# A 128 x 128 product-key table on one core: candidates of the choice cut from 256 to 64, and the first rows of the second products made earlier

## The edit

The diff is whole. (1) Of the 16 x 16 sums of two sorted lists only those are formed that can be among the sixteen largest: the sum of places a and b needs (a+1)(b+1) at most 16, and four rectangles (`SUMS`) cover these with 64 sums. A position p among 64 is turned into its two places by arithmetic (`dve_sides`), where before a shift and a mask did it. (2) The loads of stored rows 0 to 2 are issued by GpSimd after pair 59 instead of after pair 63; VectorE gates the rows of pair 0 ahead of its splits of pair 62, ScalarE copies their high part after the activation of pair 62, and VectorE makes the low part ahead of its splits of pair 63. Pair 1 and later pairs keep their order.

```diff
--- before.py
+++ after.py
@@ -289,6 +289,7 @@
 
 CHOICE = 17
 SCATTER, SCATTERED = 18, 58
+ROUND = 8388608.0
 
 
 def groups(p):
@@ -2503,6 +2504,10 @@
 
 
 class Peer:
+
+
+    SUMS = [(0, 1, 16), (1, 4, 8), (4, 8, 4), (8, 16, 1)]
+
     def __init__(self, S, layer):
         self.S, self.layer = S, layer
         aux = S.aux_views(S_AUX)
@@ -2519,6 +2524,7 @@
         self.PB = R.get(8, 16)
         self.PAf = R.get(8, 16)
         self.PBf = R.get(8, 16)
+        self.PPf = R.get(8, 16)
         self.oh = R.get(8, 16, 16)
         self.sel = [R.get(3, 128) for _ in range(2)]
         self.gs = R.get(16)
@@ -2613,22 +2619,28 @@
                     self.act_places(act, t)
             for t0 in groups(p):
                 self.act_scatter(act, t0)
+            if p == 62:
+                self.act_high(act, 0)
         for p, i in steps(64, 2):
             if p == 0:
-                h = self.hs[i % 2]
-                act.wait_ge(S.vdone, "p.hg", n, i)
-                if i >= 2:
-                    act.wait_ge(S.product, "p.down", n, i - 2)
                 if i == 1:
                     for k in range(2):
                         act.wait_ge(S.load(f"spill{n}_{k}"), "spill", 62 + k)
-                act.cp(h[:, 0:512], self.hb[i % 3], ("p.hh", n, i))
+                if i:
+                    self.act_high(act, i)
             else:
                 act.fed(2)
         if n == 0:
             act.wait_ge(S.product, "rows", self.norm_out)
             act.wait_ge(S.vdone, "p.hl", n, 63)
             act.load("aux_s1", S.aux[:, 0:places(S_AUX)[1]], S.dram["s_aux"][1])
+
+    def act_high(self, act, i):
+        S, n = self.S, self.layer
+        act.wait_ge(S.vdone, "p.hg", n, i)
+        if i >= 2:
+            act.wait_ge(S.product, "p.down", n, i - 2)
+        act.cp(self.hs[i % 2][:, 0:512], self.hb[i % 3], ("p.hh", n, i))
 
     def act_early(self, act, i):
         S, n = self.S, self.layer
@@ -2681,19 +2693,29 @@
         for p in range(64):
             for t0 in groups(p):
                 self.dve_scatter(dve, t0)
+            if p == 62:
+                self.dve_gated(dve, 0)
+            elif p == 63:
+                self.dve_low(dve, 0)
             dve.fed(2)
         for k, i in steps(64, 3):
-            if k == 0:
-                r3 = self.hb[i % 3].rearrange("p (i t) -> p i t", i=2)
-                dve.wait_ge(S.load(f"back{n}_{i % 3}"), "back", i)
-                dve.wait_ge(S.acted, "p.G", n, 252)
-                dve.tt(r3, r3, self.Gt[:, :, 2 * i:2 * i + 2].rearrange("p t i -> p i t"), ALU.mult, ("p.hg", n, i))
-            elif k == 1:
-                h = self.hs[i % 2]
-                dve.wait_ge(S.acted, "p.hh", n, i)
-                dve.tt(h[:, 512:1024], self.hb[i % 3], h[:, 0:512].bitcast(F32), ALU.subtract, ("p.hl", n, i))
-            else:
+            if k == 2:
                 dve.fed(2)
+            elif i:
+                (self.dve_gated, self.dve_low)[k](dve, i)
+
+    def dve_gated(self, dve, i):
+        S, n = self.S, self.layer
+        r3 = self.hb[i % 3].rearrange("p (i t) -> p i t", i=2)
+        dve.wait_ge(S.load(f"back{n}_{i % 3}"), "back", i)
+        dve.wait_ge(S.acted, "p.G", n, 252)
+        dve.tt(r3, r3, self.Gt[:, :, 2 * i:2 * i + 2].rearrange("p t i -> p i t"), ALU.mult, ("p.hg", n, i))
+
+    def dve_low(self, dve, i):
+        S, n = self.S, self.layer
+        h = self.hs[i % 2]
+        dve.wait_ge(S.acted, "p.hh", n, i)
+        dve.tt(h[:, 512:1024], self.hb[i % 3], h[:, 0:512].bitcast(F32), ALU.subtract, ("p.hl", n, i))
 
     def dve_tops(self, dve, t, i0):
         S, n = self.S, self.layer
@@ -2723,17 +2745,17 @@
         iota16 = S.C["iota"][:, 0:16]
         VV, II, IIf, SC, PP, oh, sel, gs = self.VV[t], self.II[t], self.IIf, self.SC, self.PP, self.oh, self.sel[t], self.gs
         dve.cp(IIf, II.bitcast(U32))
-        cand = self.Sc[t].rearrange("p (h s) n -> p h (s n)", s=2)
+        cand = self.Sc[t].rearrange("p (h s) n -> p h (s n)", s=2)[:, :, 0:64]
         v4 = VV.rearrange("p (h s) k -> p h s k", s=2)
         i4 = IIf.rearrange("p (h s) k -> p h s k", s=2)
-        c4 = cand.rearrange("p h (a b) -> p h a b", a=16)
-        dve.tt(c4, bc(v4[:, :, 0, :], 3, 16), bc(v4[:, :, 1, :], 2, 16), ALU.add)
+        at = 0
+        for a0, a1, width in self.SUMS:
+            w = (a1 - a0) * width
+            dve.tt(cand[:, :, at:at + w].rearrange("p h (a b) -> p h a b", b=width), bc(v4[:, :, 0, a0:a1], 3, width),
+                   bc(v4[:, :, 1, 0:width], 2, a1 - a0), ALU.add)
+            at += w
         self.top16(dve, [(cand[:, h, :], SC[:, h, :], PP[:, h, :]) for h in range(8)])
-        pu = PP.bitcast(U32)
-        dve.ts(self.PA.bitcast(U32), pu, 4, None, ALU.logical_shift_right, ALU.bypass)
-        dve.ts(self.PB.bitcast(U32), pu, 15, None, ALU.bitwise_and, ALU.bypass)
-        dve.cp(self.PAf, self.PA.bitcast(U32))
-        dve.cp(self.PBf, self.PB.bitcast(U32))
+        self.dve_sides(dve)
         for side, pf in ((0, self.PAf), (1, self.PBf)):
             i16 = bass.AP(iota16.tensor, iota16.offset, [list(iota16.ap[0]), [0, 8], [0, 16], [1, 16]])
             dve.tt(oh, bc(pf, 3, 16), i16, ALU.is_equal)
@@ -2741,6 +2763,24 @@
             dve.rsum(sel[:, side, :].rearrange("p (h k) -> p h k", h=8), oh)
         g3 = sel[:, 2, :].rearrange("p (h k) -> p h k", h=8)
         dve.tt(g3, SC, bc(SC[:, :, 0], 2, 16), ALU.subtract, ("p.g", n, t))
+
+    def dve_sides(self, dve):
+
+
+        p, a, b, x, y = self.PPf, self.PAf, self.PBf, self.PA, self.PB
+        dve.cp(p, self.PP.bitcast(U32))
+        dve.ts(x, p, 1.0 / 8.0, -1.4375, ALU.mult, ALU.add)
+        dve.ts(y, p, 1.0 / 4.0, -6.4375, ALU.mult, ALU.add)
+        dve.tt(x, x, y, ALU.max)
+        dve.stt(x, p, -48.4375, x, ALU.add, ALU.max)
+        dve.ts(x, x, 0.0, ROUND, ALU.max, ALU.add)
+        dve.ts(a, x, -ROUND, None, ALU.add, ALU.bypass)
+        dve.ts(x, a, 8.0, 8.0, ALU.mult, ALU.add)
+        dve.ts(y, a, 4.0, 24.0, ALU.mult, ALU.add)
+        dve.tt(x, x, y, ALU.min)
+        dve.stt(x, a, 16.0, x, ALU.mult, ALU.min)
+        dve.stt(x, a, 48.0, x, ALU.add, ALU.min)
+        dve.tt(b, p, x, ALU.subtract)
 
     def dve_gates(self, dve, t):
         S, n, gs = self.S, self.layer, self.gs
@@ -2773,15 +2813,22 @@
             for t0 in groups(p):
                 self.pool_scatter(pool, t0)
             pool.fed(2)
-        for i in range(64):
-            pool.wait_ge(S.load(f"spill{n}_{i % 2}"), "spill", i)
-            if i >= 3:
-                pool.wait_ge(S.vdone, "p.hl", n, i - 3)
-            else:
-                pool.wait_ge(S.acted, "p.G", n, 252)
-            ring = S.load(f"back{n}_{i % 3}")
-            pool.eng.dma_start(self.hb[i % 3], S.spill.ap()[n, i, :, :]).then_inc(ring.sem, ring.step(("back", i)))
+            if p == 59:
+                for i in range(3):
+                    self.pool_back(pool, i)
+        for i in range(3, 64):
+            self.pool_back(pool, i)
         pool.fed(128)
+
+    def pool_back(self, pool, i):
+        S, n = self.S, self.layer
+        pool.wait_ge(S.load(f"spill{n}_{i % 2}"), "spill", i)
+        if i >= 3:
+            pool.wait_ge(S.vdone, "p.hl", n, i - 3)
+        else:
+            pool.wait_ge(S.acted, "p.G", n, 252)
+        ring = S.load(f"back{n}_{i % 3}")
+        pool.eng.dma_start(self.hb[i % 3], S.spill.ap()[n, i, :, :]).then_inc(ring.sem, ring.step(("back", i)))
 
     def pool_scatter(self, pool, t0):
         S, n = self.S, self.layer
```

## The program it belongs to

```python
def _peer(x, wq, k1, k2, u_tab, v_tab):
    q = (xt @ wq).reshape(T, PEER_HEADS, 2, PEER_DQ_HALF)
    s1 = jnp.einsum('thd,nd->thn', q[:, :, 0], k1)
    s2 = jnp.einsum('thd,nd->thn', q[:, :, 1], k2)
    v1, i1 = lax.top_k(s1, PEER_TOPK)
    v2, i2 = lax.top_k(s2, PEER_TOPK)
    cand = (v1[..., :, None] + v2[..., None, :]).reshape(T, PEER_HEADS, PEER_TOPK * PEER_TOPK)
    cidx = (i1[..., :, None] * PEER_NKEYS + i2[..., None, :]).reshape(T, PEER_HEADS, PEER_TOPK * PEER_TOPK)
    sc, pos = lax.top_k(cand, PEER_TOPK)
    eidx = jnp.take_along_axis(cidx, pos, axis=-1).reshape(T, PEER_HK)
    gate = jax.nn.softmax(sc.astype(jnp.float32), axis=-1).astype(x.dtype).reshape(T, PEER_HK)
...
    def expert_block(args):
        xb, ib, gb = args
        ub = jnp.take(u_tab, ib, axis=0)
        act = jax.nn.gelu(jnp.einsum('td,tkd->tk', xb, ub), approximate=False)
        vb = jnp.take(v_tab, ib, axis=0)
        return jnp.einsum('tk,tkd->td', gb * act, vb)
...
def second_block(x, ...):
    h = _layer_norm(x, ln_in_g, ln_in_b)
    for l in range(DEPTH):
        mix = _mixer(h, w_in[l], ...)
        h = _layer_norm(ALPHA * h + mix, ln1_g[l], ln1_b[l])
        ffn = _peer(h, peer_wq[l], peer_k1[l], peer_k2[l], peer_u[l], peer_v[l])
        h = _layer_norm(ALPHA * h + ffn, ln2_g[l], ln2_b[l])
    return h
```

## Where the time went without the edit

| | us |
|---|---|
| median of 3 runs (3181.29 to 3190.84) | 3184.43 |
| the profiled execution: time, span | 3184.03, 3182.2 |
| busy: PE, DVE, ACT, POOL | 2995.9, 2227.2, 1847.8, 1116.0 |
| PE waiting for POOL's splits (L523), first layer (1385 to 1835 us) | 9.1 in 7 waits |
| the same, second layer (2380 to 2825 us) | 7.3 in 6 waits |

### Profiler output for the unedited kernel

The page is one execution under the profiler, slowest core; times in us unless marked ns, Lnnn a source line. Parts: engine busy times, 40 slices in busy tenths (PEclk is TensorE's granted clock), DMA queues, the critical chain, the costliest instruction groups (busy, mean ns, idle before and its releaser), DMA issues.

```text
span 3182.2 us, 48321 instructions
## 1 busy us (share of the span) xinstructions
PE 2995.9 (94%) x17718; PEld 2623.7 (82%) x17718; DVE 2227.2 (70%) x3822; ACT 1847.8 (58%) x2819; POOL 1116.0 (35%) x1029
## 2 busy tenths in 40 slices
PE   6989999897999979898999999999989999999998
PEld 6768888666788867798999988887789999988886
DVE  4468999325799976598656477776579656557777
ACT  4557888344688855455555555555554555555554
POOL 3520000331100005589666501103569766620100
PEclk9979999898899989999999999999999999999999
DMA  5349999343699953355665677775446655667775
GB/s 199 117 174 342 370 372 370 129 165 116 250 368 374 368 219 113 126 186 188 196 183 183 209 232 239 243 241 183 132 133 210 193 182 183 185 225 241 240 245 197
DMA packets 204206, 701.75 MB, mean 221 GB/s; under 512 B 23554, under 2 KB 24962, under 8 KB 203716
## 3 DMA queue, kind: packets, MB, share of 16 engines
q1 hardware_dynamic: 170640, 619.07, 58.3%
q10 hardware_dynamic: 21540, 40.78, 3.5%
q0 software_dynamic: 11792, 38.81, 3.1%
HBM read 659.77 MB, written 38.80 MB: 220 GB/s over the span
## 4 chain that ended last, share of the span: by engine, by line
PE 85%; DVE 5%; POOL 4%; ACT 2%; DMA 2%; issue 1%; ACTq 1%; DVEq 0%; POOLq 0%
PE ps L571 84%; POOL splitb L523 4%; DVE hrow L105 1%; PE ps L582 1%; DVE arena L105 1%; ACT splitb L496 1%; DMA rawb<-in_peer_u 1%; DVE arena L95 1%; ACTq L508 1%; DVE hL L95 0%; DMA rawb<-in_c_T 0%; ACT L159 0%; DVE arena L100 0%; ACT arena L159 0%; DMA rawb<-in_s_out 0%
## 5 line engine op out<-in xcount | busy, mean ns | idle before, releaser
L496 ACT ACTIVATE splitb<-rawb 128x512 fp32r<-128x512 f32 x1328 | 829.6, 631 | 949.6 <-PE ps L571 748.9
L523 POOL TENSOR_TENSOR splitb<-rawb,splitb 128x512 fp32r<-128x512 f32 x616 | 834.4, 1372 | 1322.1 <-ACT splitb L496 1314.3
L571 PE MATMUL ps<-hH,splitb 128*128 128x256 f32 x5248 | 988.3, 287 | 30.8 <-POOL splitb L523 18.0
L571 PEld LDWEIGHTS ps<-hH,splitb 128*128 128x128 f32 x5248 | 837.1, 194 | 38.6 <-issue 23.3
L571 PE MATMUL ps<-splitb,hid 128*128 128x512 f32 x3444 | 792.5, 391 | 9.9 <-issue 9.9
L523 DVE TENSOR_TENSOR splitb<-rawb,splitb 128x512 fp32r<-128x512 f32 x712 | 494.7, 713 | 420.9 <-ACT splitb L496 419.8
L571 PEld LDWEIGHTS ps<-splitb,hid 128*128 128x128 f32 x3444 | 649.4, 189 | 146.3 <-issue 10.3
L571 PE MATMUL ps<-hL,splitb 128*128 128x256 f32 x2624 | 747.5, 285 | 0.0
L571 PEld LDWEIGHTS ps<-hL,splitb 128*128 128x128 f32 x2624 | 508.9, 194 | 0.9 <-issue 0.5
L571 PE MATMUL ps<-experts_r 128*128 128x512 f32 (+2 forms) x1364 | 338.4, 397 | 16.5 <-ACT experts_r L159 9.0
L571 PEld LDWEIGHTS ps<-experts_r 128*128 128x128 f32 (+1 forms) x1364 | 256.7, 194 | 72.2 <-ACT experts_r L159 7.5
(11 more groups left out here) (158 smaller groups left out, 3211.8 us busy)
## 6 DMA issues: line engine op xcount, KB each, us to landing
rawb<-in_peer_u SPq DMA_DIRECT2D x256, 512.0 KB, 3.8
rawb<-in_peer_v SPq DMA_DIRECT2D x256, 512.0 KB, 4.2
experts<-in_moe_gu SPq DMA_DIRECT2D x228, 512.0 KB, 5.4
experts<-in_moe_d SPq DMA_DIRECT2D x108, 512.0 KB, 5.3
rawb<-in_moe_gu SPq DMA_DIRECT2D x92, 512.0 KB, 5.4
spill<-gb ACTq DMA_DIRECT2D x128, 256.0 KB, 4.2
aux<-spill POOLq DMA_DIRECT2D x128, 256.0 KB, 4.4
rawb<-in_moe_d SPq DMA_DIRECT2D x52, 512.0 KB, 5.5
```

The source lines that it names most:

```text
L496: self.eng.activation(S.split(m)[0], S.raw(n)[:, off:off + w], ACT.Copy).then_inc(S.hi.sem, S.hi.step(("half", m)))
L523: self.eng.tensor_tensor(l, raw, h.bitcast(F32), ALU.subtract).then_inc(self.low.sem, self.low.step(("half", m), *([("raw", n)] if last el ...
L571: return self.eng.matmul(o, w, x, start=start, stop=stop)
```

## Forecast, written ahead of the run

TensorE's stream was taken as the limit, with its waits at the second products' start and for GpSimd's splits. 3184.4 - 10.5 (early start) + 3.5 (choice) = 3177.4 us; predicted 3177.5, between 3168 and 3186.

## Timing with the edit

Run time stayed within half a per cent, down by 0.37%.

The changed kernel takes 3173.31 us (median of 10 runs, 3168.95 to 3180.19) against 3185.43 us for the kernel before in the same jobs: a ratio of 0.9963, 95% interval 0.9953 to 0.9973, or 11.8 us less (8.6 to 15.0). The profiled execution has a span of 3170.0 us, where before it had 3182.2.

What follows compares the result with a forecast made beforehand.

Steps and rivals of the forecast that it cites:

- the start of the second products: Second products, both layers: pair 0 follows the first products at once; about 4.4 and 6.1 us saved, 10.5 together.
- the limit then moves to pair 1: Second products behind pair 0: pair 1's rows still wait for the last store, ready near 1831.3 and 2821.2 us.
- the choice: VectorE's choice: its small operations slow GpSimd's splits, 1 to 2 us more TensorE waiting per layer, 3.5 us in all.
- the rival in which short operations each wait out a split: Choice: each small operation waits 1.4 us, choice ends late, 10 us lost per layer, 3194 us; chance of slower 0.09.

## Review

### Why the prediction was right in direction, and what it mis-sized

The forecast was 3177.5 us with a range of 3168 to 3186; 3173.31 was measured, inside the range. Its forecast of 0.55 for a change within 0.3% against 0.36 for faster leaned the wrong way: the change is faster by 0.37% (0.27 to 0.47).

**The main cause of the gain is the start of the second products.** With this part alone the kernel took 0.9969 of the time before (0.9957 to 0.9981), 9.9 us less, where the whole change gave 11.8. Before, TensorE stood for 4.43 and 5.49 us between the last first product and pair 0 of the second, and then ran at a granted clock of 0.50, the 1.2 GHz level; with the rows of pair 0 made ahead, its 24 matmuls follow at once. That the limit then moves to pair 1, which waits for the last store to land, was forecast and seen: TensorE waits 1.84 and 1.54 us behind pair 0, for a copy of ScalarE that itself waited for `DMA spill<-gb`. With the rows of odd pairs moved to a room that the stores don't use, both waits vanished, the second products took 348.3 us in each layer, and the kernel took 0.9938 of the time before (0.9922 to 0.9954).

**The size in each layer.** The forecast counted how much sooner pair 1 would start: 4.4 and 6.1 us. Measured on the second products in the profiled executions: 2.1 and 6.5 us. The second comes out near, but in part by luck. In the profile before, from which the 6.1 was read, ScalarE waited for a late load of weights at this place:

```profile
2814.54 0.63 ACT L496 ACTIVATE splitb<-rawb 128x512 fp32r<-128x512 f32 x1 [1.92 <-DMA rawb<-in_peer_v]
```

TensorE's wait was 5.49 us and the second products took 356.7. In the kernel with the 64 sums alone, which starts them the same way, no load was late there, TensorE waited 4.42 us, and they took 354.5. So some 2 of the 6.5 us belong to that one execution. In the first layer, the forecast priced no lower clock behind pair 0; after the change it fell to 0.50 behind the wait of 1.84 us, and 1512 matmuls took 344.62 us where the second layer's took 343.02. With the early start alone the clock stayed at 1.00 behind waits of 1.70 and 1.84 us, and the first layer's saving was 3.8 us. So a wait of this length may or may not cost some 1.6 us more; with the rows of odd pairs moved, and no wait, the clock stayed at 1.00 in both layers. The Trainium skill, page "TensorE: Matmul & The Clock Gate", section "What's actually happening", gives the same two levels, 1.2 and 2.4 GHz, with nothing between; the 0.74 of the window in which the clock fell is then a mean over both.

**The step that failed is the choice.** The forecast added 3.5 us, since thirteen short operations replace four and would slow GpSimd's splits, on which TensorE waits. With the 64 sums alone the kernel was 3.5 us faster (0.6 to 6.1), so this term had the wrong sign. Two things were wrong in it.

First, it had the short operations slow GpSimd. The timelines show that it is the other way round. GpSimd's splits of the kernel before while VectorE's sum of 2048 elements runs:

```profile
1401.87 4.67 POOL L523 TENSOR_TENSOR splitb<-rawb,splitb 128x512 fp32r<-128x512 f32 x2
```

And GpSimd and VectorE of the kernel after, in the middle of the arithmetic; the last line is an operation of the same kind and size while GpSimd is idle (1496.75 to 1501.30 us):

```profile
1419.38 7.61 POOL L524 TENSOR_TENSOR splitb<-rawb,splitb 128x512 fp32r<-128x512 f32 x6 [0.59 <-ACT splitb L497]
...
1420.79 3.73 DVE L100 TENSOR_SCALAR arena<-arena 128x128 f32<-128x128 f32 x3
1424.55 1.28 DVE L95 TENSOR_TENSOR arena<-arena 128x128 f32<-128x128 f32 x1
...
1497.57 0.29 DVE L95 TENSOR_TENSOR arena<-arena 128x128 f32<-128x128 f32 x1
```

Beside the long sum a split takes 2.34 us; beside the arithmetic 1.27, its usual time. It is VectorE that pays there: an operation that takes 0.29 us with GpSimd idle takes 1.28, about one split. The Trainium skill, page "SBUF — State Buffer", section "SBUF: two separate sides", calls the port pair of the two engines "an exclusive lock, not a bandwidth split", held for a whole instruction of either engine. By that rule a short operation loses a split's time and hands GpSimd little of its own, and the traces agree: 1.28 for 0.29 us on VectorE, 1.27 us a split on GpSimd.

Two kernels confirm it, both with 64 sums and the places taken by the old shift and mask: without the arithmetic the time was the same (0.9993 of before, 0.9984 to 1.0002, against 0.9989 with it), and with three unused sums of 2048 elements added to each half of the rows it was 1.0047 (1.0030 to 1.0065), with TensorE waiting 15.7 and 14.7 us for splits instead of 7.0 and 8.1. That is 1.3 us of TensorE for each added sum.

Why the 64 sums alone were faster stays open in part. The change takes away one long sum in each half of the rows, four in all, and at 1.3 us each that would be an estimated 5 us, but these sums don't follow each other, and the traces show less. In the kernel before, TensorE waits for no split for nearly 30 us after the sum of the first half, in either layer; behind the sum of the second half (1449.14 us in the first layer) it waits once in each layer, for 0.97 us and 0.98 us. The first of them:

```profile
1453.69 0.36 PE L571 MATMUL ps<-hH,splitb 128*128 128x256 f32 x1 [0.97 <-POOL splitb L523]
```

With the 64 sums both of these waits are gone, which is 2 us. All others stand where four long two-input operations look up the chosen places, and these are the same in both kernels. But in sum TensorE waited 16.9 us for splits with the 64 sums alone and 15.3 after the whole change, for 17.4 before. So the traces account for 0.5 to 2 us of the 3.5 measured, whose interval begins at 0.6. The first products, 493.6 to 495.8 us in six profiled executions with either choice, scatter by more than that.

Second, the forecast had a choice shorter by 3 us for each half. It stayed as long (47.2 for 46.4 us in the first half of the first layer), for the arithmetic took 11.7 us where the shift and mask had taken 3.8. This did not matter: with the shift and mask VectorE was done early and waited 17.10 us for ScalarE's exponential behind pair 16, and the kernel was no faster. Of the rival in which short operations each wait out a split and the choice ends too late for TensorE, the first half occurred (1.28 us for 0.29) and the second did not: TensorE takes up the chosen places with no wait in either layer, 1.1 us after VectorE's last operation in the first.

**The rest.** In the profiled executions 1.3 of 12.2 us come from stages whose code is unchanged; such stages begin up to 11 us apart from run to run (the first table's between 1322 and 1333 us). Comparisons by stage leave that out.

### What to carry to other kernels

At the seam between two long matmul stages, count what the first operand of the second stage still waits for, and make that one operand ahead; then look at the second operand, since its wait is the next limit, and at which buffer makes it wait. Where VectorE and GpSimd work side by side and GpSimd is the pacing engine, look first at VectorE's long two-input instructions that follow each other, and leave the short ones: TensorE lost 1.3 us to each of three sums of 2048 elements added in a row here, at most 1 us to a lone one, and nothing measurable to nine more operations of 128. A shorter search was worth nothing in itself here, where its result is taken up at a fixed place of the matmul stream.

### What the runs showed of the hardware that was not expected

- Waits of TensorE of nearly the same length, behind the same work, lowered the granted clock once (1.84 us, first layer after the change, then 0.50) and did not in three other cases (1.54, 1.70 and another 1.84 us).
- Contention between VectorE and GpSimd is lopsided by the length of the instruction: 128x128 operations of VectorE went from 0.29 to some 1.3 us and left the splits at 1.27, while 128x2048 sums took the splits from 1.3 to 2.3 us each.
